# Key and state-value units multiplied unsplit in fp32, with one fp32 copy of all tokens

## The diff under test

The K and VS units are made native: TensorE multiplies `raw` by `x_all`, one fp32 copy of all token columns, once for each block of 128 rows instead of three times. ScalarE's and VectorE's splits of these 20 halves go. `x_all` is written by ScalarE's affine step for the 240 other tokens and by one copy for the own ones; the split of the tokens (four copies on ScalarE, four subtractions on VectorE, those of the own tokens) goes, as do the parts of the low-rank weight. The rank product and the turning of the tokens into rows take `x_all` as well, the latter as one fp32 transpose instead of two fp32r products.

```diff
                           3: over("pre_pair", 2, 3) + over("pre_var", 0, 1)})
     slab("cc", 0, between={0: over("own_parts", 0) + over("pre_var", 2, 3), 1: over("pre_inv", 0) + over("pre_root", 0),
                            2: over("pre_twice", 0), 3: over("pre_scale", 0)})
-    slab("cx", 0, between={0: over("pre_affine", 0) + over("pre_scale", 1), 1: over("pre_split", 0),
-                           2: over("pre_affine", 1) + over("pre_scale", 2), 3: over("pre_split", 1)})
-    slab("cb", 0, between={0: over("pre_affine", 2) + over("pre_scale", 3), 1: over("pre_split", 2) + over("rank", 0),
-                           2: over("pre_affine", 3) + over("rank", 1), 3: over("pre_split", 3) + over("rank", 2)})
+    slab("cx", 0, between={0: over("pre_affine", 0) + over("pre_scale", 1), 2: over("pre_affine", 1) + over("pre_scale", 2)})
+    slab("cb", 0, between={0: over("pre_affine", 2) + over("pre_scale", 3), 1: over("rank", 0),
+                           2: over("pre_affine", 3) + over("rank", 1), 3: over("rank", 2)})
 
     slab("Q", 1, between={0: over("rank", 3), 1: over("rank_out", 0), 2: over("z", 0), 3: over("z_out", 0) + over("z", 1)})
     keys(0)
...
 def native(n):
     kind, j, i = UNITS[n]
 
-    return (kind, j) != ("down", NJ - 1) and i % SU in NATIVE.get((kind, j), NATIVE_LATER.get(kind, ()))
+    return kind in ("K", "VS") or (kind, j) != ("down", NJ - 1) and i % SU in NATIVE.get((kind, j), NATIVE_LATER.get(kind, ()))
 
 
 SPLIT = [hf for hf in range(2 * len(UNITS)) if not native(hf // 2)]
...
             raw = sb("raw", [P, PLACES, 2, HALF])
             scope.pop()
         w_lo = sb("w_lo", [P, PLACES, 2, HALF], F32R)
-        big = sb("big", [P, 2 * KT * COLS], F32R)
+        with ExitStack() as front:
+            scope.append(front)
+            x_all = sb("x_all", [P, KT, COLS])
+            scope.pop()
+        big = sb("big", [P, max(FT * ROWS, HEADS * KT * VROWS)], F32R)
         act_s = sb("act_s", [P, KT, ROWS], F32R)
         with ExitStack() as start:
             scope.append(start)
...
                 elif kind == "rank":
 
                     if j == 0:
-                        pe.wait_ge(wa1_ready, 1)
-                        pe.wait_ge(xhi_ready, 2)
+                        pe.wait_ge(gate_landed, 32)
+                        pe.wait_ge(x_own_ready, 1)
                         take(2)
-                    pe.wait_ge(xlo_ready, j + 1)
+                    pe.wait_ge(x_ready, ST * (j + 1))
                     for kt in range(ST * j, ST * (j + 1)):
-                        nc.tensor.matmul(g[2][0:2 * RANK, 0:COLS], wa1_parts[:, kt, :], x_hi[:, kt, :], start=kt == 0,
-                                         stop=False)
-                        ins = nc.tensor.matmul(g[2][0:2 * RANK, 0:COLS], wa1_parts[:, kt, :], x_lo[:, kt, :], start=False,
+                        ins = nc.tensor.matmul(g[2][0:RANK, 0:COLS], wa1_sb[:, kt, :], x_all[:, kt, :], start=kt == 0,
                                                stop=kt == KT - 1)
                     if j == NJ - 1:
                         ins.then_inc(a1_full, 1)
...
                 elif kind in ("K", "VS"):
 
                     if kind == "K" and j == 0:
-                        pe.wait_ge(xlo_ready, 4)
-                        pe.wait_ge(xhi_ready, 2)
+                        pe.wait_ge(x_ready, KT)
+                        pe.wait_ge(x_own_ready, 1)
                     b = dense_bank(kind, j)
+                    n = UNIT_OF[item]
                     for half in range(2):
-                        hi, lo = parts(UNIT_OF[item], half)
+                        wait_landed(pe, landed, last_landed, 2 * n + half)
                         for kk in range(KT // 2):
                             kt, cols = KT // 2 * half + kk, slice(kk * P, (kk + 1) * P)
-                            nc.tensor.matmul(b[:, 0:COLS], hi[:, cols], x_hi[:, kt, :], start=kt == 0, stop=False)
-                            nc.tensor.matmul(b[:, 0:COLS], hi[:, cols], x_lo[:, kt, :], start=False, stop=False)
-                            ins = nc.tensor.matmul(b[:, 0:COLS], lo[:, cols], x_hi[:, kt, :], start=False, stop=kt == KT - 1)
+                            ins = nc.tensor.matmul(b[:, 0:COLS], raw[:, n % PLACES, half, cols], x_all[:, kt, :], start=kt == 0,
+                                                   stop=kt == KT - 1)
                         ins.then_inc(half_done, 1)
                 elif kind in UNIT_KINDS:
                     b = dbank[DENSE_OF[kind, j] % 2] if i else dense_bank(kind, j)
...
                     ins.then_inc(state_full, 1)
                 elif kind == "to_rows":
 
-                    pe.wait_ge(ident_ready, 1)
                     for t, (lo, hi) in enumerate(KTILES):
                         b = take((len(KTILES) * j + t) % len(g))
                         for kk in range(ST):
-                            out = b[0:hi - lo, kk * P:(kk + 1) * P]
-                            nc.tensor.matmul(out, x_hi[:, ST * j + kk, lo:hi], ident_r[:, :], start=True, stop=False)
-                            ins = nc.tensor.matmul(out, x_lo[:, ST * j + kk, lo:hi], ident_r[:, :], start=False, stop=True)
+                            ins = nc.tensor.transpose(b[0:hi - lo, kk * P:(kk + 1) * P], x_all[:, ST * j + kk, lo:hi], ident[:, :])
                         ins.then_inc(rows_full, 1)
                 elif kind == "mix":
 
...
                 elif kind == "pre_affine":
                     act.wait_ge(scaled_ready, j + 1)
                     for kt in range(4 * j, 4 * j + 4):
-                        nc.scalar.activation(x_pre[:, kt, :], x_pre[:, kt, :], ACT.Identity,
+                        nc.scalar.activation(x_all[:, kt, CONV:COLS], x_pre[:, kt, :], ACT.Identity,
                                              scale=par[:, P_INW + kt:P_INW + kt + 1], bias=par[:, P_INB + kt:P_INB + kt + 1])\
                             .then_inc(x_ready, 1)
-                    kts = slice(4 * j, 4 * j + 4)
-                    act.wait_ge(x_ready, 4 * j + 4)
-                    nc.scalar.activation(x_hi[:, kts, CONV:COLS], x_pre[:, kts, :], ACT.Copy).then_inc(pre_hi_ready, 1)
                 elif kind == "own_parts":
 
                     act.wait_ge(xs_ready, 1)
-                    act.wait_ge(gate_landed, 48)
-                    nc.scalar.activation(wa1_parts[:, :, 0:RANK], wa1_sb[:, :, :], ACT.Copy).then_inc(wa1_hi, 1)
-                    nc.scalar.activation(x_hi[:, :, 0:CONV], act_s[:, :, 0:CONV].bitcast(F32), ACT.Copy).then_inc(xhi_ready, 1)
-                    nc.scalar.activation(x_lo[:, :, 0:CONV], act_s[:, :, LOW:ROWS].bitcast(F32), ACT.Copy).then_inc(xhi_ready, 1)
+                    nc.scalar.activation(x_all[:, :, 0:CONV], x_own[:, :, :], ACT.Copy).then_inc(x_own_ready, 1)
                 elif kind == "rank_out":
                     act.wait_ge(a1_full, 1)
-                    nc.scalar.activation(a1[:, :], g[2][0:2 * RANK, 0:COLS], ACT.Copy).then_inc(a1_ready, 1)
+                    nc.scalar.activation(a1[:, :], g[2][0:RANK, 0:COLS], ACT.Copy).then_inc(a1_ready, 1)
                     act.wait_ge(a1_ready, 1)
                     act.sem_inc(g_free[2], 1)
                 elif kind == "z_out":
-                    act.wait_ge(xlo_ready, 4)
+                    act.wait_ge(x_ready, KT)
                     for hd in range(HD // 2 * j, HD // 2 * (j + 1)):
                         act.wait_ge(z_full, hd + 1)
                         nc.scalar.activation(z[:, hd, :], g[GATE_BANK[hd]][:, 0:COLS], ACT.Identity,
...
                     dve.wait_ge(pre_sq_ready, 4)
                     stt(out=x_pre[:, kts, :], in0=x_pre[:, kts, :], scalar=0.5, in1=twice[:, None, :].to_broadcast([P, 4, PRE]),
                         op0=ALU.mult, op1=ALU.mult).then_inc(scaled_ready, 1)
-                elif kind == "pre_split":
-                    kts = slice(4 * j, 4 * j + 4)
-                    dve.wait_ge(pre_hi_ready, j + 1)
-                    tt(x_lo[:, kts, CONV:COLS], x_pre[:, kts, :], x_hi[:, kts, CONV:COLS].bitcast(F32), ALU.subtract)\
-                        .then_inc(xlo_ready, 1)
                 elif kind == "log":
                     hds = slice(HD // 2 * j, HD // 2 * (j + 1))
                     dve.wait_ge(soft_ready, j + 1)
```

More of the change, by code:

```diff
@@ L274, in build @@
         ident = sb("ident", [P, P])
-        ident_r = sb("ident_r", [P, P], F32R)
         mean_of = sb("mean_of", [P, P])
@@ L328, in build @@
             wa1_sb = sb("wa1_sb", [P, KT, RANK])
-            wa1_parts = sb("wa1_parts", [P, KT, 2 * RANK], F32R)
-            wa2_sb = sb("wa2_sb", [2 * RANK, HD * P])
-            a1 = sb("a1", [2 * RANK, COLS])
+            wa2_sb = sb("wa2_sb", [RANK, HD * P])
+            a1 = sb("a1", [RANK, COLS])
             scope.pop()
@@ L388, in build @@
         sq_own = u[:, :, :].rearrange("p t n -> p (t n)")[:, 0:KT * CONV].rearrange("p (t n) -> p t n", n=CONV)
-        x_hi = big[:, 0:KT * COLS].rearrange("p (t n) -> p t n", n=COLS)
```

(12 more changed lines are left out.)

## The computation

```python
proj = layer_norm(x) @ w_in
cb, cc, cx, q, k, v, g, a1, ga, gb = split(proj)
y_a = cb * short_conv(cc * cx, conv_state, conv_w)
gk = log_sigmoid(a1 @ w_a2 + b_a2) / 16            # a1: rank 16
o, gla_new = gla_sequence(q, k, v, gk, gla_state)  # 4 heads, keys 256, values 512
y_b = group_norm(o) * silu(g)
m = sigmoid(ga) * y_a + sigmoid(gb) * y_b
h = layer_norm(ALPHA * h + m @ w_o)
h = layer_norm(ALPHA * h + square(relu(h @ w1)) @ w2)
# D_MODEL 2048, D_FF 8192, all fp32; 16 meta + 256 prompt tokens, 8 x 4 sample tokens
```

## The kernel as it stood

| | |
|---|---|
| time, median of 3 | 928.75 us (926.61 to 928.88) |
| the profiled execution, its slowest core (core 1) | 928.5 us |
| spans of the cores | 909.1 (core 3) to 928.5 us, mean clock 0.963 and 0.934 |
| busy | PE 87%, PE weight loads 55%, VectorE 72%, ScalarE 62% |
| moved | 295.76 MB, mean 319 GB/s |
| chain that ended last | DMA 39%, PE 32%, VectorE 16%, ScalarE 7% |

### Profiler output for the unedited kernel

How to read it: one execution, slowest core, us unless ns; L and a number is a source line. 1 busy time by engine, 2 the same in 40 slices (tenths; PEclk the granted TensorE clock), 3 DMA queues, 4 the chain that set the end, 5 groups by cost and what they waited for, 6 DMA issues and landing times.

```text
span 928.5 us, 9537 instructions; the slowest of 8 cores (909.1 to 928.5 us)
## 1 busy us (share of the span) xinstructions
PE 811.9 (87%) x3386; PEld 509.8 (55%) x3386; DVE 670.6 (72%) x793; ACT 571.5 (62%) x683; POOL 50.2 (5%) x94
## 2 busy tenths in 40 slices
PE   6898999999999989899859869888888888889785
PEld 4455866777887755454426546454545434344343
DVE  5589498968869777999888777555556655555687
ACT  1488777766757777766767556555555554444564
POOL 2000000000000010000120001111110000000000
PEclk9899999788888999999999889999999999999998
DMA  9999999989899999999999999999999999999991
GB/s 279 343 344 336 298 310 290 300 288 281 278 287 326 339 348 282 339 331 323 324 330 341 342 342 335 342 343 333 343 342 347 338 337 346 342 336 344 340 331 42
DMA packets 42815, 295.76 MB, mean 319 GB/s; under 512 B 4901, under 2 KB 5686, under 8 KB 7824
## 3 DMA queue, kind: packets, MB, share of 16 engines
q1 hardware_dynamic: 41248, 290.24, 93.8%
q0 software_dynamic: 1520, 4.92, 1.6%
HBM read 292.45 MB, written 2.69 MB: 318 GB/s over the span
## 4 chain that ended last, share of the span: by engine, by line
DMA 39%; PE 32%; DVE 16%; ACT 7%; issue 3%; SPq 1%; ACTq 0%; DVEq 0%
DMA raw<-in_w 39%; DVE w_lo L1141 12%; PE dbank L631 9%; PE dbank L632 8%; ACT w_hi L910 5%; PE dbank L628 2%; PE dbank L688 2%; PE dbank L689 2%; PE dbank L690 2%; PE tbank L756 2%; PE g L847 1%; PE g L826 1%; DVE dec L1237 1%; ACT y_all L1075 0%; ACT rows_pre L1035 0%
## 5 line engine op out<-in xcount | busy, mean ns | idle before, releaser
L1141 DVE TENSOR_TENSOR w_lo<-raw,w_hi 128x1024 fp32r<-128x1024 f32 x469 | 551.0, 1221 | 230.4 <-ACT w_hi L910 228.1
L910 ACT ACTIVATE w_hi<-raw 128x1024 fp32r<-128x1024 f32 x469 | 468.3, 1049 | 220.5 <-DMA raw<-in_w 166.7
L631 PE MATMUL dbank<-w_hi,act_s 128*102 128x512 f32 x564 | 250.9, 445 | 18.4 <-DVE w_lo L1141 18.4
L632 PE MATMUL dbank<-w_lo,act_s 128*102 128x512 f32 x564 | 235.0, 417 | 0.0
L631 PEld LDWEIGHTS dbank<-w_hi,act_s 128*102 128x102 f32 x564 | 100.9, 179 | 85.8 <-DVE w_lo L1141 38.1
L631 PE MATMUL dbank<-w_hi,big 128*102 128x512 f32 (+1 forms) x272 | 118.1, 434 | 29.7 <-DVE w_lo L1141 29.7
L632 PEld LDWEIGHTS dbank<-w_lo,act_s 128*102 128x102 f32 x564 | 101.7, 180 | 33.8 <-issue 4.5
L632 PE MATMUL dbank<-w_lo,big 128*102 128x512 f32 (+1 forms) x272 | 108.5, 399 | 0.0
L628 PE MATMUL dbank<-raw,act_s 128*102 128x512 f32 x216 | 98.1, 599 | 0.4 <-DMA raw<-in_w 0.4
L631 PEld LDWEIGHTS dbank<-w_hi,big 128*102 128x102 f32 (+1 forms) x272 | 45.6, 168 | 84.1 <-DVE w_lo L1141 52.4
L628 PEld LDWEIGHTS dbank<-raw,act_s 128*102 128x102 f32 x216 | 36.7, 172 | 48.2 <-issue 44.8
(11 more groups left out here) (269 smaller groups left out, 570.9 us busy)
## 6 DMA issues: line engine op xcount, KB each, us to landing
raw<-in_w SPq DMA_DIRECT2D x271, 1024.0 KB, 18.2
raw<-in_w_vs SPq DMA_DIRECT2D x2, 1024.0 KB, 9.0
z<-in_s POOLq DMA_DIRECT2D x4, 512.0 KB, 10.3
out_gla_s<-z POOLq DMA_DIRECT2D x4, 512.0 KB, 10.1
x_pre<-in_x_pre SPq DMA_DIRECT2D x4, 480.0 KB, 8.9
raw<-in_w SPq DMA_DIRECT2D x2, 512.0 KB, 15.8
x_own<-in_x_own SPq DMA_DIRECT2D x1, 304.0 KB, 3.6
out_y<-on SPq DMA_DIRECT2D x4, 72.0 KB, 1.7
```

Source lines behind the costliest of these rows:

```text
L631: nc.tensor.matmul(bank[0:n, :], tokens[:, kt, :], hi[:, cols], start=first, stop=False)
L632: ins = nc.tensor.matmul(bank[0:n, :], tokens[:, kt, :], lo[:, cols], start=False, stop=last)
L910: nc.scalar.activation(w_hi[:, p % PARTS, :], raw[:, n % PLACES, half, :], ACT.Copy).then_inc(hi_ready, 1)
L1141: tt(w_lo[:, n % PLACES, half, :], raw[:, n % PLACES, half, :], w_hi[:, p % PARTS, :].bitcast(F32), ALU.subtract)\
```

## Timing with the edit

About level: a run takes 0.26% more time than it did.

The changed kernel is slower by a quarter of a per cent: ratio to the kernel before 1.0026, 95% interval 1.0015 to 1.0036. It is taken from the nine executions of the changed kernel between 928.08 and 931.48 us and those of the kernel before between 926.61 and 929.35 us. (The median over all 20 executions of each, 948.61 us against 928.33 us, holds eleven slow ones of the changed kernel, in which two or four cores had a mean clock of 0.92 to 0.95 and ended at 942 to 958 us; the ratio leaves such executions out.) The prediction was 912 us.

The account below looks back on a forecast made before the run. From 425 us on the weights' DMA was taken to bound the kernel, its transfers held back earlier. TensorE's 9 to 13 us plus 6 us for splits gave 15 to 19 us, a little coming back: 912 us, range 902 to 922.

Parts of the forecast that it names:

- the price of the fp32 product: K and VS units: an unsplit fp32 block product of 278 columns takes 0.29 to 0.34 us at clock 0.81.
- The gain of 1.5 to 2.2 us a unit: Six K units between 170 and 288 us, where TensorE has no idle time: 9 to 13 us together.
- The path: Transfers held back between 96 and 288 us move the end; about 28 us lost there caps the gain.
- The relief of the splits: Four units where TensorE waits for w_lo drop 9.8 us of subtractions, tokens' splits go too; 6 us counted on the path.
- The clock: In the stretch where TensorE is full, the granted clock was put at 0.81, and product times were scaled to it.
- The other side: Unsplit fp32 with a weight load every block takes 0.45 us or more a block; 935 us, chance of slower 0.04.
- Its other reason: Unsplit fp32 holds the clock down longer, so TensorE's stretch grows; 935 us, chance of slower 0.04.

## Looking back

### Why the prediction was wrong

**The main cause.** An unsplit fp32 product of a 128 x 128 weight block with 278 token columns takes TensorE 0.47 us at the full clock; the three fp32r products that it replaces take 0.39 us. A unit of 16 blocks goes from 6.2 to 7.5 us, and ten units add 13 us to an engine that is nearly always busy in that stretch, while the relief of ScalarE and VectorE is worth only about 5 us. With the clock alike and high, the unsplit products put alone into the kernel before made it slower by 0.62% (925.98 us against 919.32 us). So instead of the 912 us that were predicted (902 to 922) the changed kernel took 928 to 931 us, where the one before took 927 to 929.

**The step that failed: the price of the fp32 product.** The prediction took 5 records of an fp32 product of 240 columns in 1.18 us for 5 products, and came to 0.29 to 0.34 us a block at a clock of 0.81. An unsplit fp32 product leaves two records in the trace. The rows of the kernel before told it: the averaging of the tokens is written as 16 products of 240 columns in the program (line 649) and stands in the profile with 32 records:

```profile
L649 PE MATMUL g<-x_pre,mean_of x32: 366/366/766, 8.2 to 17.6; 128*128 128x240 f32 x32
```

The other native units likewise have twice the records that the loops issue. Read so, those rows give 0.41 to 0.47 us for 240 columns, and at least 0.47 us for 278 at full clock. The changed kernel's trace has 32 records and 7.51 us for the 16 blocks of a unit, and 9.1 us where the clock is 0.81. The gain of 1.5 to 2.2 us a unit, from which the prediction drew 9 to 13 us for the six K units of the later stretch, was a loss of 1.3 us at the full clock, and of 2.2 us at 0.81 (9.1 against 6.9 us). The Trainium skill, "FP8 and Floating Point Precision", section "TensorE Precision Notes", says that true fp32 makes four passes through the array, high by high, high by low, low by high and low by low. The trace agrees roughly in the cost: one unsplit product takes 0.47 us, 3.6 times the 0.129 us from one fp32r product of the same shape to the next at the same clock.

**The path was read rightly.** The prediction said that TensorE's time between 170 and 290 us is passed on to the end through the transfers, with a gain of at most 28 us. With half of the K and VS products left out the transfers stayed at 335 to 344 GB/s through the whole stretch on all cores and the kernel took 903.89 us, 14 us less than the kernel before. On that chip, where the kernel before has its full clock, it moved 305 and 324 GB/s in the two parts of the stretch (96 to 170 and 170 to 290 us, mean of the cores), and against 342 that is 14 us of transfers. With a fourth fp32r product a block, 21 us more of TensorE, the kernel took 19 us more. The profiles in order of what had been moved by 416 us (mean of the cores) are also nearly in the order of their ends; where the order differs, they lie within 0.3 MB. The three chips of the experiments are called A, B and C here:

| kernel | chip | clock, 170 to 290 us | MB by 416 us | slowest core, us |
|---|---|---|---|---|
| half of the products left out | A | 0.81 on six cores | 138.3 | 902.3 |
| before | A | 0.97 to 0.99 | 134.1 | 914.1 |
| a quarter of the products left out | B | 0.81 | 133.2 | 919.6 |
| changed | first comparison | 0.99 to 1.00 | 132.1 | 927.6 |
| unsplit products alone | C | 1.00 | 132.0 | 926.8 |
| before | first comparison | 0.80 to 1.00 | 131.2 | 928.5 |
| changed, addresses as before | A | 0.81 to 0.91 | 127.8 | 937.7 |
| fourth fp32r product | C | 0.99 to 1.00 | 127.8 | 936.3 |
| changed | A | 0.81 to 0.82 | 127.5 | 935.4 |
| changed | B | 0.81 to 0.83 | 125.9 | 949.4 |

**The relief of the splits was sized about rightly.** The prediction counted 6 us for the subtractions and copies that go. The unsplit products alone (13 us more of TensorE, splits gone) against the fourth product (21 us more, splits kept) give about 5 us for the splits, as an estimate.

**The clock was taken for constant.** The prediction left the granted clock at 0.81 between 170 and 290 us. In the first comparison the kernel before had 0.80 to 0.89 there on six of its eight cores, and the changed kernel 0.99 to 1.00 on all; on two other chips it was the other way round. There the changed kernel had 0.81 to 0.83 on every core, while the kernel before had 0.97 to 0.99 in its profile on the one, and on the other a mean clock of 0.95 to 0.98 over the whole run on nearly every core. The clock in this stretch is worth about 10 us to the kernel before: 928 us with the low one, 915 to 922 us with the full one. The first comparison holds a comparison at equal clock within itself: the two cores of the kernel before that kept the full clock in the stretch ended at 909 and 914 us, the eight of the changed kernel, all with the full clock, at 920 to 928 us. (Of that difference 6 to 8 us go with slower transfers, as told below.) So the full clock hid what the change cost, and this is luck: the prediction did not see it, and without it the miss would have been larger. Where the clock turned against the changed kernel it was 3.2% slower on one chip; on the other, with its buffers at the old addresses, 2.3%.

The Trainium skill, "TensorE: Matmul & The Clock Gate", section "Seeing it yourself", tells of a peak-current limiter that takes a whole die to 13/16 of the clock once three of its cores run dense matmuls. The level agrees with the 0.81 of the rows; the extent only in part, since in the first profile of the kernel before the cores 0 and 1 had 0.80 between 170 and 290 us while 2 and 3, of the same die, had 0.99 and 1.00. Why one kernel meets it on one chip and the other kernel on another stayed open. It isn't TensorE's busy time alone: on one and the same chip six cores had 0.81 with half of the products left out, where the kernel before, with more work for TensorE, had 0.97 to 0.99 on all. Nor is it the unsplit fp32 product alone, with which all cores had 0.99 to 1.00 in the first comparison and, put alone into the kernel before, on one of the other chips.

**What else came into the first result.** By 416 us the changed kernel had moved 132.1 MB a core against 131.2 in the kernel before, which is 3 us ahead. After that its transfers ran at 336 GB/s a core instead of 340 to 342, and over the 163 MB that are left this takes 6 to 8 us more. That turned a small gain into the loss of 0.26%. The buffers' addresses are not the cause: on another chip the changed kernel moved 340 GB/s, with the addresses of before and without. What was, in that comparison, is not settled. As an estimate across chips: 918 to 920 us at full clock, 7 for the products and 6 to 8 for the transfers make 931 to 935 us, a little more than the 928 to 931 us that were measured.

**The other side was named with the right price.** The prediction's strongest way to a slower kernel was a block at 0.45 us or more, with 935 us; the block took 0.47. It had a chance of 0.04, and the record count, held against the loops, would have raised it. But it looked for the reason in the weight load of every block, which no run here shows, and not in the two records of a product. Its other reason, that the unsplit products hold the clock down, fits two of the chips, but is not shown as a cause. The 935 us assumed the low clock, which the changed kernel had on other chips and not in the first comparison.

### What to carry to other kernels

Before a price is taken from records of TensorE, hold their number against the products that the program issues: an unsplit fp32 product showed two records and took 0.47 us for 278 columns, against 0.39 us for three fp32r products. Where TensorE is full, as here, leaving the splits out costs, at this number of columns; whether it pays where ScalarE or VectorE holds the end was not run. And where all cores are busy on TensorE, compare kernels only with the granted clock of the same stretch beside them, as here it was worth about 10 us and went either way.

### What the runs showed of the hardware

- The granted clock of 0.81 lasted some 160 us in one piece in the changed kernel on two chips, on all eight cores of the one and on six of the other (two had it longer, in several pieces); in the kernel before it came on six cores in the first comparison, for 154 to 160 us in all. It is neither the full 2.4 GHz nor the low level of 1.2 GHz. At 0.81 an unsplit K unit took 9.1 us, at 1.00 it took 7.5 us.
- The fp32r products of 278 columns took 0.129 to 0.131 us at a clock of 1.00 and 0.143 to 0.145 us at 0.81, so they gained less than the clock did (1.11 against 1.23); the unsplit fp32 products gained nearly all of it (1.21).
- The same kernel (the one before) took 928 us in the first comparison and 915 to 922 us on the three chips of the experiments.
